# The scan's output laid out with the eight steps of a chunk apart

## The diff under test

The region is seen as (block, step, chunk) and no longer as (block, chunk, step). The Gelu of step j writes 272 elements side by side. The GLU products read the positions in their old order through a pattern of (chunk, step), the step being the inner one: 272 elements (544 bytes) from one element to the next, and back after eight. The products, their order and the waits are the same.

```diff
@@ stage_s5
-        g2r = gy5T[0:17, 3, :, :].rearrange("p c s -> p (c s)").bitcast(F32)[:, 0:D]
+        g2r = gy5T[0:17, 3, :, :].rearrange("p s c -> p (s c)").bitcast(F32)[:, 0:D]
...
-                        e.activation(gy5T[:, q, :, j], pb[2 + j % 2][:, 0:NCH], AF.Gelu_apprx_tanh).then_inc(s_y, 1)
+                        e.activation(gy5T[:, q, j, :], pb[2 + j % 2][:, 0:NCH], AF.Gelu_apprx_tanh).then_inc(s_y, 1)
@@ stage_merge
-                        ins = e.matmul(pb[3][:, 0:tn], wz2[r][:, k, :], gy5Tf[:, k, t0:t0 + tn], start=(k == 0), stop=(k == 3))
+                        ins = e.matmul(pb[3][:, 0:tn], wz2[r][:, k, :], gy5T[:, k, :, t0 // 8:(t0 + tn) // 8].rearrange("p s c -> p c s"), start=(k == 0), stop=(k == 3))
...
-                        ins = e.matmul(pb[2][:, 0:tn], wz1[r][:, k, :], gy5Tf[:, k, t0:t0 + tn], start=(k == 0), stop=(k == 3))
+                        ins = e.matmul(pb[2][:, 0:tn], wz1[r][:, k, :], gy5T[:, k, :, t0 // 8:(t0 + tn) // 8].rearrange("p s c -> p c s"), start=(k == 0), stop=(k == 3))
@@ build_program
-        K.gy5T = K.gyR[:].rearrange("p (q c s) -> p q c s", q=4, s=8)
-        K.gy5Tf = K.gyR[:].rearrange("p (q t) -> p q t", q=4)
+        K.gy5T = K.gyR[:].rearrange("p (q s c) -> p q s c", q=4, s=8)
```

More of the change, by code:

```diff
@@ L1128, in stage_merge @@
 def stage_merge(nc, K):
-    pb, hT, ygT, gy5Tf, mergedT, bgl = K.pb, K.hT, K.ygT, K.gy5Tf, K.mergedT, K.bgl
+    pb, hT, ygT, gy5T, mergedT, bgl = K.pb, K.hT, K.ygT, K.gy5T, K.mergedT, K.bgl
     with contextlib.ExitStack() as ph:
```

## What the kernel has to compute

```python
y5, h_re, h_im = s5_scan(s5_u, h0_re, h0_im, ...)          # 32 groups of 16 channels, 64 complex states
za = jax.nn.gelu(y5.astype(x.dtype)) @ p['w_s5_glu'] + p['b_s5_glu']
y_a = za[..., :D_MODEL] * jax.nn.sigmoid(za[..., D_MODEL:])
yg, v_rows = gmlp_gate(jax.nn.gelu(gm_u), jax.nn.gelu(gm_v), ...)
y_b = yg @ p['w_gm_out']
merged = jax.nn.sigmoid(g_a) * y_a + jax.nn.sigmoid(g_b) * y_b
x = x + gate_m * (merged @ p['w_out'])
```

## The kernel as it stood

| | |
|---|---|
| time, median of 3 runs | 1422.19 us (1421.43 to 1423.69) |
| the profiled execution's own time | 1428.65 us |
| its span, slowest core (all cores) | 1427.1 us (1413.8 to 1427.1) |
| TensorE busy | 1073.0 us (75%) |
| VectorE busy | 843.9 us (59%) |
| ScalarE busy | 535.5 us (38%) |
| GpSimd busy | 489.5 us (34%) |
| mean granted clock of TensorE, by core | 0.864 to 0.868 |

### Its profile

The page is one execution under the profiler, slowest core; times in us unless marked ns, Lnnn a source line. Parts: engine busy times, 40 slices in busy tenths (PEclk is TensorE's granted clock), DMA queues, the critical chain, the costliest instruction groups (busy, mean ns, idle before and its releaser), DMA issues. The chain is left out here.

```text
span 1427.1 us, 18053 instructions; the slowest of 8 cores (1413.8 to 1427.1 us)
## 1 busy us (share of the span) xinstructions
PE 1073.0 (75%) x5909; PEld 532.6 (37%) x5909; DVE 843.9 (59%) x1311; ACT 535.5 (38%) x787; POOL 489.5 (34%) x398
## 2 busy tenths in 40 slices
PE   0621467545640577499999969798999999999897
PEld 0421234213320233244445434343444445554443
DVE  5799964367520155555555459576674369999432
ACT  2212452423440187433333335444442145555111
POOL 3699601113102044311211100376452245564222
PEclk9965676657755689799999989899999999999999
DMA  7722425554124900233533297599982367671132
GB/s 132 112 44 88 149 87 100 93 93 73 43 9 36 111 1 1 55 54 56 67 42 41 81 244 266 120 124 133 125 75 60 112 124 69 66 71 19 40 129 90
DMA packets 190508, 122.60 MB, mean 86 GB/s; under 512 B 134974, under 2 KB 175650, under 8 KB 190271
## 3 DMA queue, kind: packets, MB, share of 16 engines
q0 software_dynamic: 149488, 56.67, 35.2%
q1 hardware_dynamic: 40928, 64.77, 15.9%
HBM read 149.58 MB, written 23.74 MB: 121 GB/s over the span
## 5 line engine op out<-in xcount | busy, mean ns | idle before, releaser
L1545 PE MATMUL pp<-hT,gy_region 128*128 128x512 bf16 (+1 forms) x1408 | 312.6, 382 | 8.2 <-DMA gy_region<-w_up 6.6
L1545 PEld LDWEIGHTS pp<-hT,gy_region 128*128 128x128 bf16 x1408 | 136.7, 98 | 175.0 <-issue 16.2
L1557 PE MATMUL pp<-wdn,aT 128*128 128x512 bf16 x748 | 161.8, 379 | 2.3 <-DVEq L1731 2.3
L1449 POOL TENSOR_TENSOR aT<-Cg,Cv 128x1024 bf16<-128x1024 f32 (+1 forms) x44 | 103.3, 2348 | 74.6 <-DVE Cv L1661 42.9
L1557 PEld LDWEIGHTS pp<-wdn,aT 128*128 128x128 bf16 x748 | 73.1, 98 | 90.3 <-issue 2.5
L1461 POOL TENSOR_TENSOR x1t<-x1t,yt 128x512 f32<-128x512 f32 x34 | 42.9, 1265 | 131.3 <-DVE yt L1698 131.3
L767 PE MATMUL pp<-uT,KC 128*128 128x272 bf16 x144 | 28.5, 337 | 70.8 <-ACT fin_p L816 66.3
L1123 POOL DMA_DIRECT2D gy_region<-w_up x44 | 41.3, 939 | 109.5 <-POOLq L1149 49.0
L1609 ACT ACTIVATE junk<-x1t 128x1024 bf16<-128x1024 f32 x17 | 18.0, 1057 | 146.3 <-POOL x1t L1461 146.3
L1582 ACT ACTIVATE Cv<-pp,bcv,wc 128x1024 f32<-128x1024 f32 (+1 forms) x44 | 52.7, 1198 | 50.9 <-PE pp L1545 50.7
L1582 ACT ACTIVATE Cg<-pp,bcv,wc 128x1024 f32<-128x1024 f32 (+1 forms) x44 | 52.9, 1202 | 42.2 <-PE pp L1545 41.9
(11 more groups left out here) (314 smaller groups left out, 2195.2 us busy)
## 6 DMA issues: line engine op xcount, KB each, us to landing
gy_region<-w_up POOLq DMA_DIRECT2D x88, 256.0 KB, 5.6
xt<-x SPq DMA_DIRECT2D x17, 512.0 KB, 4.3
xtB<-x SPq DMA_DIRECT2D x17, 512.0 KB, 5.0
x_scratch<-xtB SPq DMA_DIRECT2D x17, 512.0 KB, 4.5
x1t<-x_scratch SPq DMA_DIRECT2D x17, 512.0 KB, 3.3
y<-x1t SPq DMA_DIRECT2D x17, 512.0 KB, 2.6
wadB<-w_ada POOLq DMA_DIRECT2D x8, 1024.0 KB
wdn<-w_down POOLq DMA_DIRECT2D x8, 704.0 KB, 21.1
```

What stands on the lines that cost most here:

```text
L1449: e.tensor_tensor(aT[:, i, 0:m], Cg[n % 2][:, 0:m], Cv[n % 2][:, 0:m], ALU.mult).then_inc(s_at, 1)
L1545: ins = e.matmul(ps[:, c0:c0 + n_], W[:, k, half, :], h2T[:, k, t0 + c0:t0 + c0 + n_], start=(k == 0), stop=(k == 7))
L1557: ins = e.matmul(ps[:, h * 512:(h + 1) * 512], aT[:, kc, loc:loc + 128], wdn[:, kc, h * 512:(h + 1) * 512], start=(kc == 0), stop=(kc == 21))
```

## Timing with the edit

New time over old: 1.172, so slower.

The changed kernel takes 1667.38 us where the kernel before took 1421.81 us beside it: the ratio is 1.172 (95% interval 1.170 to 1.174), about 245 us slower. One of its four runs, 1735.02 us, fell in the chip's slower state, in which one half of the cores shows a lower clock: the ratio leaves it out, and without it the median is 1666.72 us. The forecast was 1476 us, with a range up to 1580.

The account below looks back on a forecast made before the run. The prediction took TensorE in the merge to set the time: 1422 us, less 5 us for the contiguous Gelu writes, plus 59 us for GLU reads at half rate, gave 1476 us, range 1414 to 1580.

Parts of the forecast that it names:

- the merge sets the time and TensorE is busy there without a gap: In the merge, TensorE was taken to be busy without a gap at granted clock 1.00 and to set the time.
- ScalarE's Gelu falls from 1392 to about 430 ns: In the scan's four short output phases, contiguous writes free about 31 us of ScalarE; 5 us come off the kernel.
- the strided read runs at half rate and costs 59 us: In the merge's GLU products, reading elements 544 bytes apart at half rate adds 59 us, all on the path.
- The strongest way to the other side: TensorE reads the merge's stride at full rate; only the Gelus' 5 to 7 us are left, 1416 us; faster had 0.24.
- The chance of 0.73 on slower: For the whole kernel: chances 0.73 slower, 0.24 faster, 0.03 within 0.2%.
- the forecast's own upper bound for the read: At the strided write's 3.5 ns per element, a GLU matmul takes 2 us and the merge some 500 us more.

## Afterwards

### Why the kernel became slower, and where the forecast of 1476 us went wrong

The change laid the scan's output out so that ScalarE writes it contiguously and TensorE reads it with a step in the merge's two GLU products. The main cause of the loss: TensorE reads an operand whose elements lie 544 bytes apart at less than a quarter of its pace. A 128x512 matmul of the GLU took 0.216 us before and takes 0.914 us after. The 256 wide and 64 narrow ones (0.056 to 0.229 us) stand on a stretch where TensorE never idles, so (0.914 - 0.216) x 256 + (0.229 - 0.056) x 64 = 190 us go straight into the time. The rest of the merge's growth, 65 to 67 us, is TensorE's granted clock, which these reads bring down for the matmuls behind them. With the strided read alone, the rest of the kernel as before, the merge took 459 us from its first GLU product to its last, as against 461 in the changed kernel; with the contiguous write alone it took 204, as before the change.

Point by point:

- That the merge sets the time and TensorE is busy there without a gap: right. A slower read had nowhere to hide, and the merge grew by 257 us while the kernel grew by 245.
- That ScalarE's Gelu falls from 1392 to about 430 ns, 31 us of its time, of which 5 us are on the path: right in kind. The Gelu takes 398 ns, ScalarE is 30 us less busy, and TensorE's 4.3 us of waiting for it in the scan are gone. With the contiguous write alone the kernel was 0.6% faster (0.2% to 1.0%), some 9 us; 5 us lies within that interval of 3 to 15 us.
- That the strided read runs at half rate and costs 59 us: this is the step that failed. The read cost 190 us, so the term was too small by a factor of three. No row of the kernel before showed TensorE reading with a step. The forecast took the one strided access that the rows showed, the Gelu's write with 3.5 ns more for each element, as an upper bound, and then chose a milder figure that no row bore out. A run that gave the eight GLU matmuls of a tile eight different orders showed what the step costs: steps of 4, 8 and 16 bytes take 0.23, 0.43 and 0.90 us, and 32, 64 and 544 bytes stay at about 0.9. Half rate is what a step of 8 bytes would have cost. The Trainium skill, SBUF — State Buffer, Door 1, the note on "cachelines", says that SBUF has lines of 16 bytes and that each crossing to a new line pays a penalty; the runs agree, with 1.8 ns for each. It also says that for bf16 one can stride 8 elements for free; here a step of 8 elements (16 bytes) took four times as long as the contiguous read, one of 4 elements twice as long, and only the step of 2 elements was nearly free (0.23 us against 0.216).
- The second step that failed is one the forecast did not have: the clock. It took every other matmul of the merge to keep its 0.216 us. In the changed kernel the granted clock falls from 1.00 to 0.50 (2.4 to 1.2 GHz) in each block of eight wide strided matmuls, and the twelve contiguous ones behind it take 4.85 us instead of 2.6. With the same strided matmuls issued in turn with contiguous ones, the clock was 0.98 on average over the merge instead of 0.76, the merge was 65 us shorter, and the kernel took 1612 us, 55 us less than the changed one. The profile shows TensorE 100% busy in the blocks of eight all the same. The Trainium skill, TensorE: Matmul & The Clock Gate, What's actually happening, says that the clock follows how busy the array has been; the trace does not agree if busy is what the profile calls busy. That a matmul held up by its read counts for less would reconcile the two, and no run here shows it by itself.
- The strongest way to the other side, that TensorE reads at this step at full rate and the kernel takes 1416 us: the read did not. With the same memory read straight through, the kernel took 1416 us, against 1424 us for the kernel before, run beside it. The gain of 5 to 7 us that this branch counted on lies within the measured 3 to 15 us.

The sum as measured: 190 us of reads, 65 to 67 us of clock and 9 us of gain in the scan make about 247 us, against about 245 measured. The chance of 0.73 on slower was on the right side, but the range ended at 1580 us, although the forecast's own upper bound for the read was 500 us more and would have put the time near 1920. The measured price, 1.4 ns more for each element, lies between half rate (0.216 us / 512, or 0.4 ns) and the strided write's 3.5 ns.

One number stays open: with the strided read alone the kernel took 1691 us in one execution, and 1672 was expected from the sum. The merge was as long as in the changed kernel; on the slowest core the excess lies behind it, where 632.5 us at a granted clock of 0.93 stand against 614.6 us at 0.97. What lowered the clock there is not known.

### What to carry to other kernels

When a layout must make either the writer or the reader stride, count the accesses on the engine that sets the time. Here the writer strided 32 times on an engine with slack, and the reader would do so 320 times on the one that is the limit, because each column block reads the whole array again. For TensorE, order a bf16 operand so that at least four elements are taken from every 16 bytes: a step of 4 bytes does that and took 0.23 us, against 0.216 contiguous. Pairs (0.46 us) halve the cost of a lone element and don't remove it. And where slow matmuls can't be avoided, put contiguous ones between them: here a block of eight also lowered the clock for what stood behind it, and the mixture won back 65 us of the merge.

### What the runs showed of the hardware that was not expected

- A bf16 operand of TensorE costs about 1.8 ns (an estimate, 0.92 us / 512) for every new 16 bytes its order goes to: 0.23, 0.43 and 0.90 us for 512 columns at steps of 4, 8 and 16 bytes, no more beyond (0.92 at 544). At the 544-byte step the pace does not depend on the granted clock: 0.91 us each in the four matmuls at 1.00, and 0.92 in the four in which it fell to 0.50.
- The clock fell under a TensorE that the profile calls 100% busy: eight strided matmuls of 0.914 us in a row brought it to 0.50, and the same eight with contiguous ones between them did not (0.98 over the merge).
- ScalarE's Gelu on 128x272 takes 1382 ns when it writes bf16 16 bytes apart and 398 ns when it writes in a run, 3.6 ns for each element more; TensorE's read of such a step costs 1.4 ns for each element more, (0.914 - 0.216) us / 512. A penalty seen on one engine did not give the size of another's.
